# Down projection of a dense SwiGLU layer as one plain fp32 product instead of three split ones

**Trace summary.** How to read it: one execution, slowest core, us unless ns; L and a number is a source line. 1 busy time by engine, 2 the same in 40 slices (tenths; PEclk the granted TensorE clock), 3 DMA queues, 4 the chain that set the end, 5 groups by cost and what they waited for, 6 DMA issues and landing times.

```text
span 1491.9 us, 18962 instructions
## 1 busy us (share of the span) xinstructions
PE 1278.5 (86%) x6538; PEld 1009.5 (68%) x6538; DVE 1157.1 (78%) x1332; ACT 747.3 (50%) x737; POOL 202.7 (14%) x163
## 2 busy tenths in 40 slices
PE   6938896688782558969999999999999999999994
PEld 3523675566562545458888888888888888888883
DVE  8574599889843780158979989889799898897997
ACT  1231332233320122137767767677677677776773
POOL 0000057567620000047000000000000000000000
PEclk9979898789885669969999999999999999999998
DMA  8221455565545944436979979879799799798860
GB/s 299 85 113 40 187 208 179 185 234 201 190 145 185 396 185 180 166 141 265 375 293 382 372 301 376 362 311 366 309 363 374 299 379 360 311 369 328 343 276 29
DMA packets 69374, 390.20 MB, mean 262 GB/s; under 512 B 7384, under 2 KB 22360, under 8 KB 25560
## 3 DMA queue, kind: packets, MB, share of 16 engines
q1 hardware_dynamic: 67896, 384.48, 65.6%
q0 software_dynamic: 1152, 4.19, 0.9%
q10 hardware_dynamic: 288, 1.05, 0.2%
HBM read 365.58 MB, written 24.12 MB: 261 GB/s over the span
## 4 chain that ended last, share of the span: by engine, by line
PE 66%; DVE 21%; issue 6%; ACT 4%; DMA 2%; DVEq 1%; SPq 0%; ACTq 0%
PE ps L519 17%; PE ps L521 16%; PE ps L520 16%; DVE mem L1155 9%; PE ps L895 4%; PE ps L649 3%; ACT wh L570 2%; PE ps L711 2%; DVE mem L1444 2%; PE ps L777 2%; PE ps L538 1%; DVE ffn_wl L1378 1%; DVE sg L1155 1%; DVE mem L1162 1%; PE ps L829 1%
## 5 line engine op out<-in xcount | busy, mean ns | idle before, releaser
L592 DVE TENSOR_TENSOR wl<-mem,wh 128x2048 fp32r<-128x2048 f32 x266 | 609.5, 2294 | 73.4 <-ACT wh L570 71.9
L570 ACT CAST wh<-mem 128x2048 fp32r<-128x2048 f32 x266 | 507.6, 1912 | 127.6 <-PE ps L521 127.5
L519 PE MATMUL ps<-wh,xl 128*128 128x512 f32 x704 | 281.5, 400 | 2.9 <-DVE xl L1385 1.6
L521 PE MATMUL ps<-wh,xh 128*128 128x512 f32 x704 | 275.1, 391 | 0.0
L520 PE MATMUL ps<-wl,xh 128*128 128x512 f32 x704 | 274.5, 390 | 0.0
L519 PEld LDWEIGHTS ps<-wh,xl 128*128 128x128 f32 x704 | 132.2, 188 | 29.7 <-issue 4.7
L521 PEld LDWEIGHTS ps<-wh,xh 128*128 128x128 f32 x704 | 132.2, 188 | 28.5
L520 PEld LDWEIGHTS ps<-wl,xh 128*128 128x128 f32 x704 | 132.5, 188 | 25.3
L519 PE MATMUL ps<-wh,hTl 128*128 128x512 f32 x352 | 138.0, 392 | 2.0 <-DVE hTl L607 2.0
L521 PE MATMUL ps<-wh,hTh 128*128 128x512 f32 x352 | 137.4, 390 | 0.0
L520 PE MATMUL ps<-wl,hTh 128*128 128x512 f32 x352 | 137.1, 390 | 0.0
(11 more groups left out here) (233 smaller groups left out, 1676.2 us busy)
## 6 DMA issues: line engine op xcount, KB each, us to landing
mem<-in_moe_w SPq DMA_DIRECT2D x266, 1024.0 KB, 6.7
mem<-in_ffn_w SPq DMA_DIRECT2D x33, 1024.0 KB, 4.9
w_d<-mem SPq DMA_DIRECT2D x8, 1152.0 KB, 4.2
mem<-w_d SPq DMA_DIRECT2D x8, 1152.0 KB, 7.3
w_d<-mem SPq DMA_DIRECT2D x8, 1024.0 KB, 8.7
mem<-in_glu_w SPq DMA_DIRECT2D x8, 1024.0 KB, 8.9
mem<-w_d SPq DMA_DIRECT2D x8, 1024.0 KB, 6.6
mem<-in_w_in SPq DMA_DIRECT2D x4, 1792.0 KB, 18.8
```

Of the source, the lines that this page charges most:

```text
L519: pe.matmul(o, ll, rh, start=start, stop=False)
L521: return pe.matmul(o, lh, rh, start=False, stop=stop)
L570: act.copy(wh[:, j, :], ring[:, slot, :]).then_inc(s["gu_hi" if j < 2 else "dn_hi"], 1)
L592: dve.tensor_tensor(wl[:, j, :], ring[:, slot, :], wh[:, j, :].bitcast(F32), ALU.subtract).then_inc(s["gu_lo" if j < 2 else "dn_lo"], 1)
```

**Starting point.**

| | before |
|---|---|
| time, median of 3 | 1493.22 us |
| span of the profiled execution | 1491.9 us |
| its PE / DVE / ACT busy | 86% / 78% / 50% |
| 300 to 325 us: PE / DVE / ACT busy | 18.50 / 22.33 / 7.53 us of 25 |
| granted clock 200 to 225 us / 300 to 325 us | 1.00 / 0.91 |
| chain, end of the product of h(c), c = 2, 3, 4, 5, 6 | 208.92, 238.2, 267.3, 296.7, 325.4 us |
| chain, chunk 2, the two L1378 after h | 208.92 us, 7.75 us long |
| chain, next step of VectorE (L1458, with L1385 between) | 218.02 us |
| chain, last chunk: cast of the down item / first down matmul / first norm step | 434.67 / 439.56 / 444.20 us |
| spacing of fp32r matmuls 128x512 at 284 us / at 441 us | 0.23 / 0.43 us |
| store of w1 (1 MB) / of w2 (1.15 MB), issue to landing, median | 8.7 / 4.2 us |

**Computes.**

```python
def swiglu(x, w_gate, w_up, w_down):
    return (jax.nn.silu(x @ w_gate) * (x @ w_up)) @ w_down

# even layer, after attention and gMLP (mixer_ab):
x = layer_norm(ALPHA * x + mixed, ln_g[layer, 0], ln_b[layer, 0])
ffn = swiglu(x, ffn_w_gate[i], ffn_w_up[i], ffn_w_down[i])      # 256 tokens, 1024 -> 2816 -> 1024
x = layer_norm(ALPHA * x + ffn, ln_g[layer, 1], ln_b[layer, 1])
# odd layer: S5 (mixer_c) and GLU, then swiglu in 8 experts, top 2 (moe_swiglu)
```

**Change tried.** The down projection of the dense layer takes its weights from the load buffer and h transposed in plain fp32, one matmul for each product. The cast and the subtraction of the down weights and the low part of h are gone. The buffer of the down weights (slot 2) is free when TensorE has used it (`ffn_down`), no longer when it has been split (`ffn_dn_lo`), and SyncE waits for that in the same place of its program as before.

```diff
-        ffn_hTh = over_mem("ffn_hTh", r.at, [MT, SUB, P])
-        ffn_hTl = over_mem("ffn_hTl", r.at + MT * FC, [MT, SUB, P])
+        ffn_hT = mem[:, r.at:r.at + MT * FC].rearrange("z (m t n) -> z m t n", m=MT, t=SUB)
...
@@ SyncE, load_next(c)
                 for j in range(2):
                     sp.wait_ge(s["ffn_gu_lo"], c * 2 + (3 + j))
                     load_ffn(c + 2, j)
-                sp.wait_ge(s["ffn_dn_lo"], c + 1)
+                sp.wait_ge(s["ffn_down"], c + 1)
                 load_ffn(c + 1, 2)
...
-            sp.wait_ge(s["ffn_dn_lo"], NCH - 1)
+            sp.wait_ge(s["ffn_down"], NCH - 1)
             load_ffn(NCH - 1, 2)
             store_w1(KT - 2)
             store_t(KT - 1)
...
@@ TensorE
             def ffn_down(c, start, stop):
-                pe.wait_ge(s["ffn_hT_lo"], c + 1)
-                pe.wait_ge(s["ffn_dn_lo"], c + 1)
+                pe.wait_ge(s["ffn_hT"], c + 1)
+                pe.wait_ge(ffn_full[2], 16 * (c + 1))
                 for m in range(MT):
                     for t in range(SUB):
                         for b in range(2):
                             w = slice(t * D + b * 512, t * D + (b + 1) * 512)
-                            mm = products(pe, bank(2 * m + b), (ffn_hTh[:, m, t, :], ffn_hTl[:, m, t, :]),
-                                          (ffn_wh[:, 2, w], ffn_wl[:, 2, w]),
-                                          start and t == 0, stop and t == SUB - 1)
+                            mm = pe.matmul(bank(2 * m + b), ffn_hT[:, m, t, :], ring[:, 2, w],
+                                           start=start and t == 0, stop=stop and t == SUB - 1)
...
@@ ScalarE, ffn_act(c)
-                ffn_hi(c, 2, first)
+                if not first:
+                    act.wait_ge(s["ffn_down"], c)
                 act.wait_ge(s["ffn_tr"], c + 1)
-                act.copy(ffn_hTh[:].rearrange("z m t n -> z (m t n)"), ps[:, 6, 0:MT * FC]).then_inc(s["ffn_hT_hi"], 1)
+                act.copy(ffn_hT.rearrange("z m t n -> z (m t n)"), ps[:, 6, 0:MT * FC]).then_inc(s["ffn_hT"], 1)
...
@@ VectorE, ffn_dve(c)
-                ffn_lo(c, 2)
-                dve.wait_ge(s["ffn_hT_hi"], c + 1)
-                low_of(ffn_hTl[:].rearrange("z m t n -> z (m t n)"), ps[:, 6, 0:MT * FC],
-                       ffn_hTh[:].rearrange("z m t n -> z (m t n)")).then_inc(s["ffn_hT_lo"], 1)
```

More of the change, by code:

```diff
@@ L251, in build @@
             glu_ps glu_sig glu_z
-            ffn_gu_hi ffn_gu_lo ffn_dn_hi ffn_dn_lo ffn_used ffn_silu ffn_h ffn_tr
-            ffn_hT_hi ffn_hT_lo ffn_down ffn_tile x1_lo
+            ffn_gu_hi ffn_gu_lo ffn_used ffn_silu ffn_h ffn_tr
+            ffn_hT ffn_down ffn_tile x1_lo
             gu_used gu_hi gu_lo dn_hi dn_lo silu_ok h_ok tr_ps hT_hi hT_lo down_ok
@@ L1032, in ffn_hi @@
                 if not first:
-                    act.wait_ge(s["ffn_used" if j < 2 else "ffn_down"], 2 * c + (j - 1) if j < 2 else c)
-                act.copy(ffn_wh[:, j, :], ring[:, j, :]).then_inc(s["ffn_gu_hi" if j < 2 else "ffn_dn_hi"], 1)
+                    act.wait_ge(s["ffn_used"], 2 * c + (j - 1))
+                act.copy(ffn_wh[:, j, :], ring[:, j, :]).then_inc(s["ffn_gu_hi"], 1)
             for j in range(2):
@@ L1376, in ffn_lo @@
             def ffn_lo(c, j):
-                dve.wait_ge(s["ffn_gu_hi" if j < 2 else "ffn_dn_hi"], 2 * c + (j + 1) if j < 2 else c + 1)
+                dve.wait_ge(s["ffn_gu_hi"], 2 * c + (j + 1))
                 dve.tensor_tensor(ffn_wl[:, j, :], ring[:, j, :], ffn_wh[:, j, :].bitcast(F32),
-                                  SUB_).then_inc(s["ffn_gu_lo" if j < 2 else "ffn_dn_lo"], 1)
+                                  SUB_).then_inc(s["ffn_gu_lo"], 1)
             for j in range(2):
```

**Outcome.** New time over old: 1.0124, so slower.

The changed kernel takes 1512.95 us (median of 4 runs, 1507.53 to 1514.22) against 1493.36 us before (4 runs beside it, 1491.43 to 1495.61). The ratio is 1.0124, with a 95% interval of 1.011 to 1.0138: slower by 1.2%, about 19 us. The profiled execution has a span of 1512.3 us, against 1491.9 us before.

What follows compares the result with a forecast made beforehand. VectorE was taken to pace the steady chunks, with SyncE's wait for the down projection, delaying w1's store, deciding the result. Sum 1493.2 - 6.5 + 11 + 9.5 = 1507; predicted 1506 us, 1489 to 1516, slower 0.72.

Steps and rivals of the forecast that it cites:

- The strongest rival: Behind one load w1's store lands in 4.2 us; steady period kept, tail costs 5, first chunks give 9.4: 1489 us; faster 0.14.
- Steady chunks gain nothing from VectorE's lighter load: Dense layer, steady chunks: the removed subtractions (2.4 and 0.7 us) run beside 6 us of TensorE, so no gain.
- First chunks, -6.5: Chunks 0 to 2 of the dense layer: the removed split work lies on the chain; 6.5 of a possible 9.4 us gained.
- TensorE about 2 us slower in a chunk: Down projection: plain products at 0.95 us each against 3 x 0.23 split, about 2 us more per chunk, inside TensorE's idle time.
- Steady chunks, +11: Six steady chunks: w1's store lands 33.4 us after h, ScalarE wants to overwrite w1 at 31.4; 1.9 us each, +11.
- The 33.4 us: Steady chunks: time from h to the landing of w1's store, some 8.5 us after its issue.
- the fixed 24.4 us from h to the store: Steady chunks: the plain down projection, which releases w1's store, ends 24.4 us after h; before, the store left 5 us after.
- Last chunk, +9.5: Last chunk: w1's store lands near 445.3, last down projection starts near 447 instead of 439.56, first half 2 us longer: +9.5.
- the 2 us for plain products at the low clock: Last chunk: the first half of the last down projection is 2 us longer at the low clock.

**Why the prediction was right, and which terms it mis-sized.**

**The main cause.** The kernel became slower because SyncE runs its program in order and now waits for the down projection before it reloads the down weights; the store of table w1 stands behind that wait and behind the 1 MB reload, and ScalarE, which may overwrite w1 only when the store has landed, then TensorE and VectorE wait for it (ScalarE 2.0 to 4.1 us in each steady chunk, 8.16 us in the last). With the store moved ahead of the wait, and all plain products kept, the kernel took 1489.32 us instead of 1512.95, ratio to the kernel before 0.997 (0.9956 to 0.9983). With only the late wait put into the old kernel it took 1508.0 us instead of 1493.24. Exchanging only store and reload behind the wait gave 1493.33 us. The plain products alone cost nothing, as the first of these runs shows; behind the late store they lengthen a loop that has closed.

**The side and the size.** The forecast was 1506 us, 1489 to 1516, slower; measured are 1512.95 us. That is 7 us above the forecast and 3 us below the upper end of its range. In the dense layer the forecast had +14.0 us and the traces have +18.5: a gain of 7.8 us in the first chunks, losses of 13.7 in the steady chunks (from h of chunk 3 to h of chunk 9) and of 12.7 in the last. The other 2 us between the profiled spans lie where no kernel was changed, and no term stood for them. The strongest rival, that the store of w1 would land as early as that of w2 (4.2 us) and the kernel take 1489 us, did not come: the store landed 8.3 to 8.9 us after its issue.

**Steady chunks gain nothing from VectorE's lighter load: right.** The removed splits ran while VectorE waited for TensorE. With the store out of the way the six steady chunks took 173.0 us against 174.6, though VectorE had about 3.1 us less to do in each.

**First chunks, -6.5: right, a little small.** There the splits of VectorE lie on the chain. Measured -7.8 us, and -7.7 and -7.5 in the two other kernels with plain products. The kernel that kept the splits, and had only the late wait, had none of it.

**TensorE about 2 us slower in a chunk: too large.** A chunk of plain down products takes 6.88 us, 0.86 each, where 0.95 had been read from the output projection. The split one takes 5.5 us, so the step is 1.4 us. The Trainium skill, "FP8 and Floating Point Precision", section "TensorE Precision Notes", gives true fp32 four passes through the array. The trace agrees nearly: 0.86 us is 3.8 times the 0.227 us between fp32r matmuls of the same shape.

**Steady chunks, +11: the mechanism right, the term too small at +13.7.** The forecast was that w1's store would leave 24.4 us after h, land 8.5 us later and come 1.9 us too late in each chunk. The landing was right (8.3 to 8.9 us). The 33.4 us that it gave for both together hold 0.5 us that it did not name (24.4 + 8.5 = 32.9); from the end of the down projection to the issue of the store 0.8 us pass in the trace. What failed is the fixed 24.4 us from h to the store. It was right for the first steady chunk (23.9 us, 227.74 to 251.63), but each late store holds up gate and up and with them the down projection that releases the next store: 25.4 us in the next chunk, 28.2 to 29.1 in the five after it. The loop runs from one store of w1 to the next, 30.0 to 33.0 us and 32.0 in the mean, and not from h.

TensorE's clock goes with the length of a round: between the transposes of h and the rest of w1's TensorE idles a second time, 1.6 to 3.7 us, and in the first 5 us behind that the granted clock was 1.00 in one round, 0.66 in two and 0.50, its lower level (1.2 of 2.4 GHz), in three. From the landing of the store to the end of gate and up it took 13.9 us in the round at 1.00, 15.5 and 15.4 in the two at 0.66 and 16.5 to 16.6 in the three at 0.50. In the old kernel with only the late wait, whose second gap was 0.5 us or less, the same work took 14.1 to 15.3 us. Why the clock fell in some rounds and not in others is open: the longest gap was not followed by the lowest clock, and no run changed the clock alone.

The Trainium skill, "TensorE: Matmul & The Clock Gate", section "HAM oscillation — how this bites in real kernels", tells of a matmul kernel with a wait for a transfer in each round, after which the next round starts at the lower clock. Five of the six rounds here agree (0.50 or 0.66), the first does not (1.00).

**Last chunk, +9.5: too small at +12.7, in two steps of the sum.** Gate and up of chunk 10, the last, came late and slow: they start 7.6 us after ScalarE's copy of h of chunk 9 instead of 4.1 (w1's store is waited for there too, 2.49 us), and take 12.1 us instead of 11.1. These 4.5 us the forecast had left out. The longer down projection adds 1.4 us. From its end to the last down projection 11.9 us pass (443.3 to 455.2) instead of 5.0, as the store of w1 is waited for once more; the forecast had 10.7 for it (436.3 to 447). Wrong the other way was the 2 us for plain products at the low clock: their first half took 4.5 us, at a granted clock of 0.78, and the split one had taken 4.6, at 0.64. The sum is 3.5 + 1.0 + 1.4 + 6.9 - 0.1 = 12.7.

**Two causes that do not add.** The late wait alone cost the steady chunks +2.0 us, plain products alone (store early) -1.6, both together +13.7. The old loop through VectorE took 29.1 us for a chunk. The loop from one store of w1 to the next takes 28.8 to 29.7 us with split products, about the same, and up to 33.0 with plain ones, 32.0 in the mean. As long as the new loop is no longer than the old one it costs nothing; above, every microsecond counts, and the plain products add 1.4 us of down projection and about 1.0 us of work at a lower clock to it.

**Left open.** About 5 of the 20 us between the profiled spans lie after the dense layer, in code that no kernel changed, and 3 us come off before it. The three other kernels measured have 2 to 4 us more there too, the one with the old products among them. In the changed kernel 3.0 of it are the GLU matmuls, 58.2 us instead of 55.2, whose first 7 us had a granted clock of 0.58 instead of 1.00. They took 55.2 us with the late wait alone and with the store ahead of the reload, and 56.9 us with the store ahead of the wait (0.76 in the first 7 us). Each figure is of one profiled execution, so whether this belongs to the kernel or to the execution is not shown; the remainder is open.

**What to carry to other kernels.**

When a change lets a buffer go later, look at the queue of the engine that reloads it: everything behind that wait, in program order, is late too, and the transfer that matters may be another one than the reload. Put first the stores whose buffers are wanted soonest; here the order of two neighbouring DMA issues was worth 20 us, and moving one ahead of the wait turned a loss of 1.2% into a gain of 0.3%. Before taking an engine's slack as free, add up the next longest loop, with what the change does to it: with the late wait it was as long as VectorE's here (28.8 to 29.7 us against 29.1), and 1.4 us more work on TensorE, with the lower clock in most rounds, took it to 32.0.

**What the runs showed of the hardware that was not expected.**

- A store of 1 MB landed 5.1 us after its issue when it stood ahead of a 1 MB load issued 0.6 us later, 8.3 to 8.9 us when it stood behind it, and 10.7 to 11.7 us behind two such loads and a store of 1.15 MB. The last cost nothing, as ScalarE wanted the buffer later.
- TensorE had two gaps in each steady chunk of the changed kernel, 3.9 to 5.4 us and then 1.6 to 3.7 us. The granted clock of the first 5 us behind the second was 1.00, 0.50, 0.66, 0.50, 0.66 and 0.50, and the same work took 13.9 us after the first of these gaps and 15.4 to 16.6 us after the others. The lowest clock did not follow the longest gap.
